# The last unit of each layer weighted in groups of 4, 4, 2, 2, 2, 1 and 1 rows

### Which function is being tuned?

```python
u = jnp.take(u_tab, experts, axis=0)                    # (token, head, 16, 1024)
v = jnp.take(v_tab, experts, axis=0)
h = jax.nn.gelu(jnp.einsum('thkd,td->thk', u, xb))
return jnp.einsum('thk,thkd->td', gates * h, v)
...
x = layer_norm(ALPHA * x + peer_ffn(x, ...), ln2_g, ln2_b)
```

### What does the change do?

In each layer the 31 first units keep their four groups of four rows. The last unit is cut into groups of 4, 4, 2, 2, 2, 1 and 1 rows. Group size sets how many dot products come before one chain of tanh and weights, and how wide its small operations are. The waits on the count of diagonals follow the new ends.

```diff
+    cuts = [[(k, GROUP) for k in range(0, TOPK, GROUP)] for _ in range(UNITS)]
+    cuts[-1] = [(0, 4), (4, 4), (8, 2), (10, 2), (12, 2), (14, 1), (15, 1)]
+    ends = [unit * TOPK + k + size for unit in range(UNITS) for k, size in cuts[unit]]
+
+    def number_of(unit, g):
+        return unit * (TOPK // GROUP) + g
...
                 def dots(unit, g):
-                    for k in range(GROUP):
-                        row = unit * TOPK + g * GROUP + k
+                    first, size = cuts[unit][g]
+                    for k in range(size):
+                        row = unit * TOPK + first + k
...
                 def weights(unit, g, gated):
-                    n = unit * (TOPK // GROUP) + g
+                    n, size = number_of(unit, g), cuts[unit][g][1]
                     dve.wait_ge(th_ready, n + 1)
                     if n >= WK:
-                        dve.wait_ge(diag_full, GROUP * (n - WK + 1))
+                        dve.wait_ge(diag_full, ends[n - WK])
...
-                    for g in range(TOPK // GROUP):
+                    for g in range(len(cuts[unit])):
                         gated = dots(unit, g)
                         next(parts, None)
                         weights(unit, g, gated)
...
-                    for g in range(TOPK // GROUP):
-                        n = unit * (TOPK // GROUP) + g
+                    for g, (first, size) in enumerate(cuts[unit]):
+                        n = number_of(unit, g)
                         act.wait_ge(z_ready, n + 1)
...
                         act.wait_ge(w_ready, n + 1)
-                        for k in range(GROUP):
-                            row = n * GROUP + k
+                        for k in range(size):
+                            row = unit * TOPK + first + k
                             if row >= NDIAG:
                                 act.wait_ge(row_free, row - NDIAG + 1)
```

More of the change, by code:

```diff
@@ L1381, in dots @@
                     after(done)
-                    zg = z[:, g % 2, :]
-                    step(nc.vector.scalar_tensor_tensor(z_cube[:, :], zg, 0.044715, zg, ALU.mult, ALU.mult))
-                    nc.vector.scalar_tensor_tensor(z_in[:, g % 2, :], z_cube[:, :], 1.0, zg, ALU.add,
+                    zg = z[:, g % 2, 0:size]
+                    step(nc.vector.scalar_tensor_tensor(z_cube[:, 0:size], zg, 0.044715, zg, ALU.mult, ALU.mult))
+                    nc.vector.scalar_tensor_tensor(z_in[:, g % 2, 0:size], z_cube[:, 0:size], 1.0, zg, ALU.add,
                                                    ALU.mult).then_inc(z_ready, 1)
-                    return mark(nc.vector.tensor_tensor(z_gate[:, :], zg, gate[:, unit % 2, g * GROUP:(g + 1) * GROUP],
+                    return mark(nc.vector.tensor_tensor(z_gate[:, 0:size], zg, gate[:, unit % 2, first:first + size],
                                                         ALU.mult))
                 def weights(unit, g, gated):
-                    n = unit * (TOPK // GROUP) + g
+                    n, size = number_of(unit, g), cuts[unit][g][1]
                     dve.wait_ge(th_ready, n + 1)
                     if n >= WK:
-                        dve.wait_ge(diag_full, GROUP * (n - WK + 1))
+                        dve.wait_ge(diag_full, ends[n - WK])
                     after(gated)
-                    nc.vector.scalar_tensor_tensor(weight[:, n % WK, :], th[:, g % 2, :], 1.0, z_gate[:, :], ALU.add,
+                    nc.vector.scalar_tensor_tensor(weight[:, n % WK, 0:size], th[:, g % 2, 0:size], 1.0, z_gate[:, 0:size], ALU.add,
                                                    ALU.mult).then_inc(w_ready, 1)
@@ L1498, in _ @@
                     with_queries = job < len(jobs)
-                    for g in range(TOPK // GROUP):
-                        n = unit * (TOPK // GROUP) + g
+                    for g, (first, size) in enumerate(cuts[unit]):
+                        n = number_of(unit, g)
                         act.wait_ge(z_ready, n + 1)
-                        nc.scalar.activation(th[:, g % 2, :], z_in[:, g % 2, :], ACT.Tanh, scale=GELU_C).then_inc(th_ready, 1)
+                        nc.scalar.activation(th[:, g % 2, 0:size], z_in[:, g % 2, 0:size], ACT.Tanh, scale=GELU_C).then_inc(th_ready, 1)
                         if with_queries and g == 3:
```

### Where does the old version spend its time?

One profiled execution on the slowest core, in us unless ns is written; L12 is line 12 of the kernel. 1 busy time (PEld: TensorE's weight loads), 2 busy tenths in 40 slices (PEclk: granted clock), 3 DMA queues, 4 the chain that ended last, 5 costly groups with the idle time before them and its releaser, 6 DMA issues. The chain is left out here.

```text
span 3993.0 us, 37325 instructions
## 1 busy us (share of the span) xinstructions
PE 3343.3 (84%) x11224; PEld 1862.6 (47%) x11224; DVE 2477.8 (62%) x6502; ACT 845.0 (21%) x2379; POOL 1716.6 (43%) x1326
## 2 busy tenths in 40 slices
PE   6987998999887777777779789979997777787876
PEld 4775887444332333333358668844443333333332
DVE  3327234767777777777641643277677777778774
ACT  1236231111111111111122632211111111111111
POOL 0334444344444445444524434434444454444442
PEclk8999998999999999999999999989998989988998
DMA  8231223999999999999932223279999999999996
GB/s 205 88 105 40 93 91 120 399 404 415 421 421 421 421 411 421 417 403 421 418 112 91 74 65 95 94 273 406 405 422 421 421 421 412 421 413 413 412 417 288
DMA packets 193793, 1218.91 MB, mean 305 GB/s; under 512 B 20560, under 2 KB 26720, under 8 KB 61664
## 3 DMA queue, kind: packets, MB, share of 16 engines
q0 software_dynamic: 147456, 1073.81, 65.3%
q1 hardware_dynamic: 46176, 143.20, 11.5%
HBM read 1206.71 MB, written 9.44 MB: 305 GB/s over the span
## 5 line engine op out<-in xcount | busy, mean ns | idle before, releaser
L1263 POOL DMA_INDIRECT uv_ring<-uv_tab,idx_all x1024 | 1224.9, 1196 | 1409.5 <-PE psum L1549 1310.7
L1379 DVE CUSTOM_DVE_ANT_0 uv_ring<-uv_ring,x 128x1024 f32<-128x1024 f32 x1024 | 1234.1, 1223 | 585.9 <-DMA uv_ring<-uv_tab,idx_all 585.6
L1548 PE MATMUL psum<-uv_ring,diag 128*128 128x512 f32 x2048 | 1146.1, 643 | 461.1 <-ACT diag L1510 461.0
L1549 PE MATMUL psum<-uv_ring,diag 128*128 128x512 f32 x2048 | 1107.8, 624 | 0.0
L1548 PEld LDWEIGHTS psum<-uv_ring,diag 128*128 128x128 f32 x2048 | 396.1, 203 | 1036.7 <-ACT diag L1510 629.3
L1549 PEld LDWEIGHTS psum<-uv_ring,diag 128*128 128x128 f32 x2048 | 413.8, 202 | 537.8 <-issue 537.8
L1510 ACT ACTIVATE diag<-ident,weight 128x128 f32<-128x128 f32 x1024 | 341.1, 392 | 511.5 <-PE psum L1549 258.2
L1502 ACT ACTIVATE th<-z_in 128x4 f32<-128x4 f32 x256 | 52.2, 204 | 1551.1 <-DVE z_in L1384 1551.1
L547 POOL TENSOR_TENSOR w_lo<-raw_mw,w_hi 128x1024 fp32r<-128x1024 f32 x96 | 229.9, 2395 | 326.4 <-POOLq L546 326.4
L1528 PE MATMUL psum<-xT,wq 128*128 128x512 f32 (+2 forms) x576 | 250.1, 552 | 14.1 <-DMA wq<-w_q 12.6
L547 POOL TENSOR_TENSOR y_lo<-raw_w,y_hi 128x1024 fp32r<-128x1024 f32 x56 | 136.4, 2435 | 244.3 <-POOLq L546 244.3
(11 more groups left out here) (208 smaller groups left out, 3602.0 us busy)
## 6 DMA issues: line engine op xcount, KB each, us to landing
raw_mw<-w_merge SPq DMA_DIRECT2D x96, 512.0 KB, 3.4
raw_w<-w_proj SPq DMA_DIRECT2D x56, 512.0 KB, 3.4
wq<-w_q SPq DMA_DIRECT2D x36, 576.0 KB, 8.1
uv_ring<-uv_tab,idx_all POOLq DMA_INDIRECT x1024, 16.9
wm<-w_mem SPq DMA_DIRECT2D x4, 2048.0 KB, 22.8
bias_rows<-ext_sb SPq DMA_DIRECT2D x1, 5120.0 KB, 56.3
bias_odd<-bias_rows SPq DMA_DIRECT2D x2, 2048.0 KB, 8.8
bias_even<-bias_rows SPq DMA_DIRECT2D x2, 1536.0 KB, 7.4
```

The source lines that it names most:

```text
L1263: nc.gpsimd.indirect_dma_start(ring[:, slot, :], None, uv_rows, bass.IndirectOffsetOnAxis(ap=idx_all[:, unit, k:k + 1], axis=0)).then_inc( ...
L1379: done = mark(nc.vector.tensor_tensor_reduce(u, u, tokens, 1.0, 0.0, ALU.mult, ALU.add, z[:, g % 2, k:k + 1]))
L1548: pe.matmul(acc(tile, 0), d, v[:, 0:512], start=False, stop=last)
L1549: pe.matmul(acc(tile, 1), d, v[:, 512:1024], start=False, stop=last).then_inc(row_free, 1)
```

### How long did it take before?

| | |
|---|---|
| median of three runs | 3997.25 us |
| the profiled execution | 3994.9 us, span 3993.0 us |
| PE busy | 3343.3 us (84%) |
| DVE busy | 2477.8 us (62%) |
| ACT busy | 845.0 us (21%) |
| POOL busy | 1716.6 us (43%) |
| software DMA queue (the gathers) | 1073.81 MB, 65.3% of 16 engines' span |
| dot products, L1379 | x1024, mean 1223 ns, 585.9 us idle before them, 585.6 of it on the gathers |
| mean granted TensorE clock | 0.943 |

### Did it help?

The edit hardly moved the run time (-0.27%).

With the change the kernel takes 3987.86 us (median of 7 runs, 3982.32 to 3988.28) against 3997.43 us (7 runs): 9.6 us or 0.24% less. The ratio worked out from all the runs, and not from the two medians, is 0.9973 with a 95% interval of 0.9963 to 0.9982, that is between 7.2 and 14.8 us less. The forecast was 3986.8 us in a range of 3981.5 to 3992.0. The profiled execution took 3988.0 us; its span is 3986.1 us, 6.9 us shorter than that of before.

The account below looks back on a forecast made before the run. The prediction took each layer's end to hang on the arrival of table rows, then on TensorE. Per layer 5.4 us less 0.2 us gave 5.2 us, 10.4 us for both, hence 3986.8 us, range 3981.5 to 3992.0.

Parts of the forecast that it names:

- The arrivals do not move: Last unit of a layer: dot products start 2.48 us apart, each on its row's landing, and no landing should move.
- The added chains fit between two dots: VectorE and ScalarE: three added chains of small operations a layer fit between dots, where one already leaves 0.42 us of waiting.
- Three rows less, 5.4 us a layer, less 0.2 us because TensorE is late for row 15: 5.2 us: TensorE at each layer's end: three rows of 1.79 us go off the path, row 15 starts 0.2 us late; 5.2 us gained.
- The same 5.2 us in layer 1, since the rows around the end ran at full speed: End of layer 1: TensorE at full clock, so the gain is 5.2 us there too.
- The forecast's rival: TensorE at its lower clock for both layers' last eight rows: each ends 7 us later, 4011 us; slower by over 0.2%: 0.02.
- Rows released singly pile up no queue: TensorE in the last unit: about 1.79 us a row, less than the 2.48 us between arrivals, so no queue.
- The layers add: Both layer ends: 5.2 us less in each, 10.4 us for both; all that follows shifts with the end of TensorE.

### Why was the prediction right, and what it mis-sized?

The main cause: at the end of each layer TensorE had to add the last four rows after the last dot product, 1.79 us each, and with the change only one. The time from the start of the last dot to the statistics of the layer norm fell from 9.72 us to 4.76 us in layer 0 and to 6.67 us in layer 1, 8.0 us together; the time fell by 9.6 us, from 3997.43 to 3987.86 us. The forecast had 10.4 us for the two layers. Its time, 3986.8 us, came within 1.1 us of the median, but part of that nearness is luck, since the traced execution gave back 2.4 us less at the two ends than forecast. That it is the end of the unit, and not the finer cut as such, was shown by turning the cut round: with groups of 4, 1, 1, 2, 2, 2 and 4 rows, as many chains but four rows last, the kernel took 4001.35 us against 3997.61 us before. TensorE ran part of the last rows at its lower clock there, which made the two layer ends 4.9 us longer than before; without it the time would be near that of before (4001.35 less 4.9 us, an estimate).

- *The arrivals do not move.* Right. In the changed kernel the last dots still start 2.48 us apart, each on a wait for the DMA; one step of about 3.45 us near the end of layer 0 is there before as after.
- *The added chains fit between two dots.* Right. With one row a group the next dot still waits 0.43 us for its row.
- *Three rows less, 5.4 us a layer, less 0.2 us because TensorE is late for row 15: 5.2 us.* Near in layer 0: 4.96 us. Four rows had taken 7.17 us up to the statistics, the one that is left took 1.92 us: 5.25 us less. The last row started 2.84 us after the last dot where the free start is 2.55 us, so TensorE was 0.3 us late.
- *The same 5.2 us in layer 1, since the rows around the end ran at full speed.* This is the term that was mis-sized: it gave 3.05 us. The forecast read the clock of the last three groups of before and took it over to the change. In the trace of the change row 4 of the last unit began after 2.76 us of idle time at a granted clock of 0.50 (1.2 GHz), with steps of 1.7 us from one pair of matmuls to the next in place of 0.86. The twelve rows from there to the end took 23.98 us, where two full-clock stretches of the other runs show 1.73 to 1.76 us a row, about 21 us: some 3 us lost, and 1.9 us of it reached the end. The forecast's rival, the last eight rows at half clock, thus occurred in part: for two rows and not for eight, and at rows 4 and 5 of the 16. When the change was made in layer 1 alone, little more than one row ran at half clock, and that layer ended 5.35 us after its last dot. So this term varies from one execution to another.
- *Rows released singly pile up no queue.* Too strong. A row costs TensorE 1.72 us and arrives every 2.48 us, so 0.76 us a row is all that it can catch up. In groups of four that gap shows as idle time of 2.8 us, in which a slow stretch disappears; before, such a stretch in the first group of layer 1's last unit cut the next idle time to 1.05 us and cost the end nothing. In the finer cut TensorE starts from the lag of a whole group, and the gap goes into catching up: even at full clock, in layer 0 of the change, it ran rows 4 to 11 without a pause. The last row is then added right behind its dot, and what TensorE is still late shows. The size of the queue was shown by putting rows 8 to 11 back into one group: eight rows stood in line for 14.04 us, and the two layers ended 5.70 and 6.67 us after their last dot though a single row came last; the kernel took 3989.53 us.
- *The layers add.* Right as far as it was tried. The change in layer 1 alone took 3993.61 us, 4.0 us less than the 3997.61 us before, and layer 0 kept its 9.72 us. Its interval, 1.6 to 8.8 us less, shows part of the gain and not an exact sum.

The last two cuts of the change bring less than they seem to. With 4, 4, 2, 2, 2 and 2 rows both layers end 6.28 us after their last dot, and the kernel took 3989.13 us. Beside that the change has 1.5 us less in layer 0 and 0.4 us more in layer 1. Measured in different sessions, the two medians, 3989.13 and 3987.86 us, are too near to be told apart.

Open: why the clock fell where it did. The same code began row 4 of a last unit at full clock in layer 0 of one trace and at the lower clock in layer 1, after idle times of 2.85 and 2.76 us. The 1.6 us between the 8.0 us of the two layer ends in one execution and the 9.6 us of the medians were not traced to a place. They are within the noise: the interval of the gain, 7.2 to 14.8 us, holds both 8.0 us and the 10.4 us of the forecast, and from one trace to another the stretch ahead of the last dot of layer 0 differs by up to 3.7 us and the stretch between the two layer ends by up to 3.8 us.

### What carries over to other kernels?

When a pipeline with batched steps drains, the last batch is paid in full behind the last input: cut it small there. Before doing so, compare the consumer's time for one item with the arrival step; where they are near each other, start the consumer earlier as well, or a queue takes part of the gain. The order of the pieces counts: with the small ones first and the large one last the kernel here was 3.7 us slower than with no cut.

### What did the runs show of the hardware that was not expected?

*TensorE can begin at its lower clock after a pause.* With the cut turned round (groups of 4, 1, 1, 2, 2, 2 and 4 rows) TensorE stood still for 4.53 us in layer 0 and 6.23 us in layer 1 ahead of its last four rows. The windows of that kernel, the first 7 us of the last group of layer 1:

```profile
3970.00:3973.50 3.50, 3.46 (x4) 1.50 (x5) 0.00 (x0) 0.86 (x3) 0.00 (x0) 0.50 0.00 0
3973.50:3977.00 3.50, 3.50 (x7) 1.51 (x6) 0.00 (x0) 0.00 (x0) 0.00 (x0) 0.72 0.00 0
```

Columns as above: window, length, busy us with instructions of PE, PEld (weight loads), DVE, ACT and POOL, granted clock, DMA share, GB/s. The granted clock was 0.50 (1.2 GHz) when the group began and was 1.00 (2.4 GHz) from 3977.0 us on, while TensorE was busy; from the last dot to the statistics it took 2.2 and 2.7 us more than the 9.72 us before. The length of the pause alone does not decide it. In layer 0 of the kernel before, TensorE began its last four rows at full clock after 3.75 us of idle time. In layer 0 of the turned cut it fell to half clock after 2.22 us:

```profile
2015.52 1.40 PE L1558 MATMUL psum<-uv_ring,diag 128*128 128x512 f32 x2 [2.22 <-ACT diag L1520]
2016.72 1.91 PE L1559 MATMUL psum<-uv_ring,diag 128*128 128x512 f32 x2
```

The Trainium skill ("TensorE: Matmul & The Clock Gate", Part 1) has it that "the default state is throttled, and activity releases the throttle". This trace agrees with it, with 0.50 after the pause and 1.00 once TensorE had gone on working.

*Rows kept arriving 2.48 us apart after most of their bytes were in.* A row is 1.05 MB, so the last four are 4.2 MB; in the last 9.9 us before the last dot only 47 GB/s, some 0.5 MB, were moved. The windows of the kernel before, the last 20 us of arrivals in layer 1:

```profile
3945.20:3955.20 10.00, 8.71 (x20) 3.34 (x18) 5.50 (x12) 1.49 (x5) 2.94 (x2) 1.00 1.01 421
3955.20:3965.10 9.90, 7.13 (x16) 2.96 (x16) 5.49 (x12) 1.48 (x5) 0.00 (x0) 1.00 0.12 47
```

In the second window the DMA engines are busy for 0.12 of the time, between 3961 and 3965 for 0.05, near the share of one engine in 16, while the dots of the last four rows still start one by one, each after a wait for its DMA. The Trainium skill ("DMA: Bandwidth & Descriptors", "Why a DMA increments its semaphore by 16 and not by 1") says that all 16 engines count into the semaphore of such a DMA and that only the full 16 means landed. The share of 0.05 beside arrivals every 2.48 us agrees with one engine being behind; that it is a single one is read from the share and was not tested.
